# A hybrid decoder layer on one core: the low weight parts of the last down projection, made by ScalarE and an adding DMA

## The chip, the cores and the metric

The kernel runs on one core of a Trainium2 chip. TensorE (PE) multiplies matrices into PSUM, VectorE (DVE), ScalarE (ACT) and GpSimd (POOL) work element by element, SyncE (SP) issues most DMAs, and 16 DMA engines move the bytes. The metric is the device time of one execution in microseconds, as the median of several runs. A row of the profile names an engine, the line of the kernel, the operation and the tiles (written tile, arrow, read tiles).

## The reference

One decoder layer over 512 tokens of width 1024: a half-step SwiGLU feed-forward, a pair of token mixers (sparse and dilated attention), a second half-step SwiGLU feed-forward, and a final RMS norm. The change lies in the second feed-forward:

```python
def swiglu(h, w_in, w_out):
    u, v = jnp.split(h @ w_in, 2, axis=-1)
    return (jax.nn.silu(u) * v) @ w_out
...
x = x + 0.5 * swiglu(rmsnorm(x, norm_ffn2[l]), ffn2_w_in[l], ffn2_w_out[l])
return rmsnorm(x, norm_final)
```

Here `w_out` has 2816 x 1024 float32 weights, and `silu(u) * v` has 512 x 2816 values.

## The kernel before

**Two parts for each operand.** Every float32 operand of a matmul is kept as a high part, rounded to the matmul's format (`F32R`), and a low part, the rest. A product is the sum of three passes: high by high, high by low, low by high. So each weight tile `w_raw` that lands in SBUF is turned into `w_hi` (ScalarE copies it with rounding, line 722, `act_split`) and `w_lo` (VectorE subtracts `w_hi` from `w_raw`, line 984, `dve_split`).

**Units and slots.** All weights come as units j = 0, 1, 2, ... of up to 128 x 2048 values (1 MB). `w_raw`, `w_hi` and `w_lo` have two slots each, and unit j lives in slot j % 2. SyncE loads a unit with two DMAs of 512 KB (line 543, `load`) once the low part of the unit two before is written, since the raw slot is then free. ScalarE writes `w_hi` once the unit has landed and PE is done with the unit two before (`release(j - 2)`). VectorE writes `w_lo` when ScalarE is done (`hi_ready`). PE begins with unit j when `lo_ready` says that both parts stand.

**The second down projection.** In the second feed-forward the product with `w_out` is made by `pe_natural_down` (from line 1450), with tokens as the PSUM rows. It takes 11 units d = 0 to 10 (`FT // 2`), each of two rows of 128 weights by 1024 columns. For each unit PE goes through four token tiles, two halves of the columns, two weight rows and three passes: 48 matmuls of 128 x 512 (lines 1473 to 1475). Unit 0 also adds the residual through 32 short transposes (line 1468). The units 0 and 1 have their parts made within the up projection's last steps. For the units 2 to 10 ScalarE runs a plain loop of `act_split` and VectorE a plain loop of `dve_split`; neither has other work between them. GpSimd's program has ended by then: its last instruction is the DMA that loads the final norm's gain (line 705). After the last unit, `act_final` and `dve_final` make the final norm and SyncE stores the output.

Of the kernel before, what the change touches and what calls it, by code (L numbers as in the profile page):

```python
# [26 lines left out]
ALU = mybir.AluOpType  # L27
ACT = mybir.ActivationFunctionType
AX = mybir.AxisListType
F32 = mybir.dt.float32  # L30
# [10 lines left out]
FT = FF // P  # L41
# [25 lines left out]
SLOT = 16 * P  # L67
# [34 lines left out]
def build(nc, x, positions, norm_ffn1, ffn1_w_in, ffn1_w_out, norm_mix, w_in, cmp_pos, cmp_w1, cmp_w2,  # L102
# [3 lines left out]
    with outer:  # L106
        def sem(name):
            return outer.enter_context(nc.semaphore(name))
# [138 lines left out]
        FFN2 = MIX0 + len(MU)  # L247
# [8 lines left out]

        landed = [sem("weights_landed_0"), sem("weights_landed_1")]
        hi_ready = sem("weight_hi_ready")
        lo_ready = sem("weight_lo_ready")
        part_landed = [sem(f"first_unit_part_landed_{h}") for h in range(3)]  # L260
        part_hi = sem("first_unit_part_hi_ready")
# [146 lines left out]
        def before_in_slot(j):  # L408

            return j - 2  # L410

        def release(j):

# [131 lines left out]
        def sync_ffn(sp, base, wi, wd, before=None):  # L545
            wi, wd = ktiles(wi[0]), ktiles(wd[0])
            k0 = base

            def up(i, s, wait):
                f = 2 * i + s  # L550
                if wait:
                    sp.wait_ge(lo_ready, k0 + f - 1)
                load(sp, None, (base + s) % 2,
                     [((0, KD, P), wi[:, :, bass.ds(f * P, P)]), ((KD * P, KD, P), wi[:, :, bass.ds(f * P + FF, P)])])

            if before:
                before()
            for s in range(1 if before else 0, 2):
                up(0, s, base > 0)
            with sp.Fori(1, FT // 2) as i:  # L560
                for s in range(2):
                    up(i, s, True)
            if base:
                for d in range(FT // 2):
                    sp.wait_ge(lo_ready, k0 + FT + d - 1)
                    load(sp, None, (base + FT + d) % 2,
                         [((i * D, 1, D), wd[:, 2 * d + i:2 * d + i + 1, :]) for i in range(2)])
                return
            with sp.Fori(0, KD) as m:
                for s in range(2):  # L570
                    sp.wait_ge(lo_ready, k0 + FT + 2 * m + s - 1)
                    load(sp, None, (base + s) % 2,
                         [((0, 6, P), wd[:, s * HALF:s * HALF + 6, bass.ds(m * P, P)]),
                          ((6 * P, 5, P), wd[:, s * HALF + 6:(s + 1) * HALF, bass.ds(m * P, P)])])
# [108 lines left out]
        @block.gpsimd  # L683
        def _(pl):
            for i, g in ((1, norm_mix[0]), (2, norm_ffn2[0]), (3, norm_final)):
                pl.dma_start(vec_rows[i * KD:i * KD + KD, :], g.rearrange("(m p) -> m p", p=P)).then_inc(vec_landed, 16)
            pl.dma_start(vec_rows[32:64, :], cmp_pos[0].rearrange("v (j r) d -> (v j) (r d)", r=2)).then_inc(vec_landed, 16)
            pl.wait_ge(x_landed[2], 16 * TT)
            pl.dma_start(cos_t[:, :].bitcast(I32), positions.broadcast_to([P, T])).then_inc(pos_landed, 16)
            pool_squares(pl, 1)  # L690
            pl.wait_ge(ffn_sems[0]["unit_done"], FU)
            pl.dma_start(mask[:, :], masks).then_inc(small_landed, 16)
            for kv, dst in enumerate(cmp_w1_tiles):
                pl.dma_start(dst, cmp_w1[0, kv].rearrange("(j q) h -> q j h", q=P)).then_inc(w1_landed, 16)
            pl.dma_start(w2[:, :, :], cmp_w2[0].rearrange("v h d -> h v d")).then_inc(small_landed, 16)
            nc.gpsimd.memset(k_cmp[:, :], 0.0)
            nc.gpsimd.memset(probs_t[:, :, :], 0.0).then_inc(padded, 1)
            for c in range(len(CH)):
                if c in ROPED:
                    pool_rope(pl, c)  # L700
                elif by_class(CH[c][3]):
                    pool_values_by_class(pl, c)
            pool_squares(pl, 2)
            pl.wait_ge(acc_done, KD * 3)
            pl.dma_start(gain_row[:, :, :].rearrange("p a c -> p (a c)"),
                         norm_final.rearrange("(a d) -> a d", a=1).broadcast_to([P, D])).then_inc(gain_row_landed, 16)

        def act_split(act, j, it=0):


            s, k = j % 2, j
            if j >= N_UNITS:
                return
            act.wait_ge(landed[s], landed_at[j] + 32 * it)
            if k >= 2:
                done, value = release(before_in_slot(j))
                act.wait_ge(done, value + 2 * it)  # L720
            w = width_of(j)
            nc.scalar.activation(w_hi[:, s, 0:w], w_raw[:, s, 0:w], ACT.Copy).then_inc(hi_ready, 1)  # L722

        def act_split_first(act, h):
            act.wait_ge(part_landed[h] if h < 3 else landed[0], 32)
# [250 lines left out]
        def dve_split(dve, j, it=0, half=None):  # L976

            s, k = j % 2, j
            if j >= N_UNITS:
                return  # L980
            w = width_of(j)
            c = slice(0, w) if half is None else slice(half * w // 2, (half + 1) * w // 2)
            dve.wait_ge(hi_ready, k + 1 + 2 * it)
            lo = V.tensor_tensor(w_lo[:, s, c], w_raw[:, s, c], w_hi[:, s, c].bitcast(F32), ALU.subtract)  # L984
            if half != 0:
                lo.then_inc(lo_ready, 1)
# [54 lines left out]
        def dve_ffn(dve, i, base, norm):  # L1041
            S = ffn_sems[i]

            def evac(f, s):
                dve.wait_ge(S["unit_done"], f + 1)
                V.tensor_tensor(tmp_a[:, :], ps[:, 2 * s, :], rstd_row[:, :], ALU.mult).then_inc(S["gate_scaled"], 1)  # L1046
                if not (isinstance(f, int) and f == 0):
                    dve.wait_ge(S["prod_lo"], f)
                V.tensor_tensor(tmp_b[:, :], ps[:, 2 * s + 1, :], rstd_row[:, :], ALU.mult).then_inc(S["value_scaled"], 1)
                dve.wait_ge(S["silu_ready"], f + 1)  # L1050
                dve.wait_ge(S["value_scaled"], f + 1)
                V.tensor_tensor(tmp_b[:, :], tmp_a[:, :], tmp_b[:, :], ALU.mult).then_inc(S["prod_ready"], 1)
                dve.wait_ge(S["prod_hi"], f + 1)
                V.tensor_tensor(tile_of(p_lo, f), tmp_b[:, :], tile_of(p_hi, f).bitcast(F32),  # L1054
                                ALU.subtract).then_inc(S["prod_lo"], 1)

            def residual(m0, it=0):
                v = KD * (norm + 1) + m0 + it
                dve.wait_ge(S["unit_done"], FT + 2 * (m0 + it + 1))
                V.scalar_tensor_tensor(out=tile_of(xT, m0 + it), in0=ps[:, 4 + m0 % 2, :], scalar=0.5,  # L1060
                                       in1=tile_of(xT, m0 + it), op0=ALU.mult, op1=ALU.add).then_inc(x_new, 1)
                dve_gain(dve, norm + 1, m0, it)

            dve_rstd(dve, norm)
            dve_split(dve, base + 2)
            dve_row(dve, norm)
            evac(0, 0)
            dve_split(dve, base + 3)
            evac(1, 1)
            if i == 0:  # L1070
                dve_rope_tables(dve, 0)
            with dve.Fori(1, FT // 2 - 1) as it:
                for s in range(2):
                    dve_split(dve, base + s + 2, it)
                    evac(2 * it + s, s)
            for s in range(2):
                dve_split(dve, base + FT + s)
                evac(FT - 2 + s, s)
                if i == 0:
                    dve_rope_tables(dve, 1 + s)  # L1080
            if i:
                for d in range(2, FT // 2):
                    dve_split(dve, base + FT + d)
                return
            with dve.Fori(0, KD // 2 - 1) as it:
                for ml in range(2):
                    dve_split(dve, base + FT + 2 * ml + 2, 2 * it)
                    dve_split(dve, base + FT + 2 * ml + 3, 2 * it)
                    residual(ml, 2 * it)
            for ml in range(2):  # L1090
                for h in range(2):
                    dve_split(dve, base + FU - 2 + 2 * ml + h)
                residual(KD - 2 + ml)
# [356 lines left out]
        def pe_natural_down(pe, base):  # L1450
            S = ffn_sems[1]
            for d in range(FT // 2):
                j, ends = base + FT + d, d == FT // 2 - 1
                sl = j % 2
                pe.wait_ge(lo_ready, j + 1)
                pe.wait_ge(S["prod_lo"], 2 * d + 2)
                if d == 0:
                    pe.wait_ge(x_doubled, 1)
# [419 lines left out]
```

## Time and profile before

| what | value |
|---|---|
| median of 3 runs | 1171.13 us (1170.54 to 1171.53) |
| span of the profiled execution, first to last instruction | 1170.0 us |
| PE busy in the span | 1155.9 us (99%) |
| VectorE busy | 553.7 us (47%) |
| ScalarE busy | 390.2 us (33%) |
| GpSimd busy | 159.2 us (14%) |
| mean granted TensorE clock | 0.997 of full speed |

The page lists no separate time of the profiled execution; its span is 1.1 us under the median of the runs, and that much lies around it. "Busy" is an average over stages with different limits, so what matters for a change in one stage is which wait ends last in that stage. "Landing" of a DMA is the moment when its semaphore shows it complete.

### The profile page before, as it was taken

How to read it: one execution, taken by the hardware profiler on the slowest of the kernel's cores; microseconds unless marked ns; L12 is line 12 of the kernel's file. 1: busy time of each engine (PE TensorE's matmuls, PEld its weight loads, DVE VectorE, ACT ScalarE, POOL GpSimd, SP SyncE). 2: the span in 40 equal slices, each digit the busy share in tenths (PEclk: the TensorE clock that was granted, in tenths of full speed). 3: DMA queues.
4: the chain of work that ended last, by engine and by line, in shares of the span. 5: the costliest groups of instructions: out<-in, count | busy, mean ns of one | idle time of the engine just before them, and what ended most of it. 6: DMA issues, size and time to landing. Idle time of an engine off the chain costs nothing.

```text
span 1170.0 us, 16754 instructions
## 1 busy us (share of the span) xinstructions
PE 1155.9 (99%) x6863; PEld 952.8 (81%) x6863; DVE 553.7 (47%) x834; ACT 390.2 (33%) x515; POOL 159.2 (14%) x190
## 2 busy tenths in 40 slices
PE   9999999999999999999999999999999999999997
PEld 6888888888888988877778888888888888888886
DVE  6544344463223466566776444553544434432113
ACT  6323323232223133443445422333532332321112
POOL 1000000000111472346770000021000000000000
PEclk9999999999999999999999999999999999999999
DMA  7332333323335931424132133333333233222221
GB/s 230 108 108 75 104 108 81 87 74 99 99 99 134 203 91 45 95 52 80 45 81 54 48 99 91 108 108 90 108 108 103 77 108 107 77 103 80 100 72 72
DMA packets 192229, 111.47 MB, mean 95 GB/s; under 512 B 31984, under 2 KB 186016, under 8 KB 192176
## 3 DMA queue, kind: packets, MB, share of 16 engines
q1 hardware_dynamic: 187616, 104.97, 33.0%
q0 software_dynamic: 4400, 5.61, 1.9%
q8 instruction: 39, 0.64, 0.2%
q10 hardware_dynamic: 160, 0.14, 0.0%
q14 instruction: 14, 0.11, 0.0%
HBM read 105.71 MB, written 2.10 MB: 92 GB/s over the span
## 4 chain that ended last, share of the span: by engine, by line
PE 95%; DVE 3%; issue 0%; DMA 0%; ACT 0%; SPq 0%; ACTq 0%; DVEq 0%
PE ps L1391 22%; PE ps L1392 21%; PE ps L1393 21%; PE ps L1547 3%; PE ps L1546 3%; PE ps L1548 3%; PE ps L1473 3%; PE ps L1474 3%; PE ps L1475 3%; PE ps L1625 2%; PE ps L1669 1%; PE ps L1698 1%; PE ps L1423 1%; PE ps L1425 1%; PE ps L1429 1%; PE ps L1644 1%
## 5 line engine op out<-in xcount | busy, mean ns | idle before, releaser
L984 DVE TENSOR_TENSOR w_lo<-w_raw,w_hi 128x2048 fp32r<-128x2048 f32 (+5 forms) x111 | 223.6, 2014 | 386.2 <-ACT w_hi L722 385.9
L1391 PE MATMUL ps<-xg_hi,w_hi 128*128 128x512 f32 x936 | 367.4, 393 | 0.0
L1393 PE MATMUL ps<-xg_hi,w_lo 128*128 128x512 f32 x936 | 364.4, 389 | 0.0
L1392 PE MATMUL ps<-xg_lo,w_hi 128*128 128x512 f32 x936 | 364.4, 389 | 0.0
L722 ACT ACTIVATE w_hi<-w_raw 128x2048 fp32r<-128x2048 f32 (+3 forms) x99 | 179.4, 1812 | 377.2 <-PE ps L1393 230.6
L1391 PEld LDWEIGHTS ps<-xg_hi,w_hi 128*128 128x128 f32 x936 | 175.7, 188 | 37.5 <-issue 1.6
L1393 PEld LDWEIGHTS ps<-xg_hi,w_lo 128*128 128x128 f32 x936 | 175.7, 188 | 36.6
L1392 PEld LDWEIGHTS ps<-xg_lo,w_hi 128*128 128x128 f32 x936 | 175.8, 188 | 35.7
L1473 PE MATMUL ps<-w_hi,p_hi 128*128 128x512 f32 x176 | 69.2, 393 | 0.0
L764 ACT ACTIVATE tmp_a<-tmp_a 128x512 f32<-128x512 f32 x44 | 27.8, 632 | 124.2 <-DVE tmp_a L1046 124.2
L1475 PE MATMUL ps<-w_hi,p_lo 128*128 128x512 f32 x176 | 68.6, 390 | 0.0
L1474 PE MATMUL ps<-w_lo,p_hi 128*128 128x512 f32 x176 | 68.5, 389 | 0.0
L1546 PE MATMUL ps<-p_hi,w_hi 128*128 128x512 f32 x176 | 68.5, 389 | 0.0
L1547 PE MATMUL ps<-p_lo,w_hi 128*128 128x512 f32 x176 | 68.5, 389 | 0.0
L1548 PE MATMUL ps<-p_hi,w_lo 128*128 128x512 f32 x176 | 68.5, 389 | 0.0
L646 POOL COPY sumsq<-square 128x512 f32<-128x512 f32 x2 | 1.5, 750 | 409.8 <-ACT square L753 409.8
L828 ACT ACTIVATE probs<-ps,stat 128x128 f32<-128x128 f32 (+2 forms) x64 | 32.9, 528 | 55.6 <-DVE stat L1171 55.4
L1054 DVE TENSOR_TENSOR p_lo<-tmp_b,p_hi 128x512 f32 (+1 forms) x44 | 30.5, 692 | 38.4 <-ACT p_hi L766 38.4
L1391 PE MATMUL ps<-slot,w_hi 128*128 128x512 f32 x112 | 43.7, 390 | 0.2 <-DVE xT L1374 0.2
L1392 PE MATMUL ps<-slot,w_hi 128*128 128x512 f32 x112 | 43.6, 389 | 0.0
L1393 PE MATMUL ps<-slot,w_lo 128*128 128x512 f32 x112 | 43.6, 389 | 0.0
L660 POOL DMA_DIRECT2D tmp_a<-pool x72 | 37.8, 532 | 39.9 <-DVE pool L1141 36.5
(221 smaller groups left out, 1369.5 us busy)
## 6 DMA issues: line engine op xcount, KB each, us to landing
w_raw<-in_ffn_w_in SPq DMA_DIRECT2D x86, 512.0 KB, 5.1
w_raw<-in_w_in SPq DMA_DIRECT2D x32, 512.0 KB, 5.2
w_raw<-in_ffn_w_out SPq DMA_DIRECT2D x22, 512.0 KB, 4.1
w_raw<-in_ffn_w_out SPq DMA_DIRECT2D x16, 384.0 KB, 3.5
w_raw<-in_w_in SPq DMA_DIRECT2D x24, 256.0 KB, 4.5
w_raw<-in_ffn_w_out SPq DMA_DIRECT2D x16, 320.0 KB, 4.0
w_raw<-in_w_out SPq DMA_DIRECT2D x8, 512.0 KB, 4.5
x_nat<-in_x SPq DMA_DIRECT2D x8, 256.0 KB, 4.8
```

The source lines that it names most:

```text
L660: pl.dma_start(tmp_a[at + i:at + i + 8, :], x[at + j:at + j + 8, :]).then_inc(swap_landed, 16)
L722: nc.scalar.activation(w_hi[:, s, 0:w], w_raw[:, s, 0:w], ACT.Copy).then_inc(hi_ready, 1)
L984: lo = V.tensor_tensor(w_lo[:, s, c], w_raw[:, s, c], w_hi[:, s, c].bitcast(F32), ALU.subtract)
L1391: mm(out, ah, bh, start=(first and i == 0), stop=False)
L1392: mm(out, ah, bl, start=False, stop=False)
L1393: last = mm(out, al, bh, start=False, stop=(final and i == len(pairs) - 1))
L1473: mm(bank, ph, wh, start=False, stop=False)
L1474: mm(bank, ph, wl, start=False, stop=False)
L1475: last = mm(bank, pl, wh, start=False, stop=(ends and i == 1))
L1546: mm(bank, ah, p_hi[:, f, :], start=(f == 0), stop=False)
L1547: mm(bank, ah, p_lo[:, f, :], start=False, stop=False)
L1548: last = mm(bank, al, p_hi[:, f, :], start=False, stop=(f == FT - 1))
```

## The change

For the units d = 2 to 10 of the second down projection (nine units, `SUMMED`) VectorE no longer makes the low part. ScalarE, after it has written `w_hi`, waits for its own result and writes minus `w_hi` into the `w_lo` slot. GpSimd waits for that (`minus_hi`) and issues a DMA from the raw slot into the `w_lo` slot that adds to what is there (`accum_op=ALU.add`), so that `w_lo` becomes raw minus high. Its landing (`lo_summed`, one semaphore for each slot) takes the place of `lo_ready` for PE and for SyncE's loads of units that reuse the raw slot.

```diff
+        minus_hi = sem("last_weights_minus_hi_ready")
+        lo_summed = [sem(f"last_weights_lo_summed_{s}") for s in range(2)]
...
+        SUMMED = [FFN2 + FT + d for d in range(2, FT // 2)]
+
+        def wait_low(eng, j):
+            if j in SUMMED:
+                eng.wait_ge(lo_summed[j % 2], 16 * (SUMMED.index(j) // 2 + 1))
+            else:
+                eng.wait_ge(lo_ready, j + 1)
...
                 for d in range(FT // 2):
-                    sp.wait_ge(lo_ready, k0 + FT + d - 1)
+                    wait_low(sp, k0 + FT + d - 2)
...
                          norm_final.rearrange("(a d) -> a d", a=1).broadcast_to([P, D])).then_inc(gain_row_landed, 16)
+            for n, j in enumerate(SUMMED):
+                pl.wait_ge(minus_hi, n + 1)
+                pl.dma_start(w_lo[:, j % 2, 0:SLOT], w_raw[:, j % 2, 0:SLOT], accum_op=ALU.add).then_inc(lo_summed[j % 2], 16)
...
             nc.scalar.activation(w_hi[:, s, 0:w], w_raw[:, s, 0:w], ACT.Copy).then_inc(hi_ready, 1)
+            if j in SUMMED:
+                act.wait_ge(hi_ready, j + 1)
+                nc.scalar.activation(w_lo[:, s, 0:w], w_hi[:, s, 0:w].bitcast(F32), ACT.Copy,
+                                     scale=-1.0).then_inc(minus_hi, 1)
...
             if i:
-                for d in range(2, FT // 2):
-                    dve_split(dve, base + FT + d)
                 return
...
-                pe.wait_ge(lo_ready, j + 1)
+                wait_low(pe, j)
```

## Rows read from the trace of the kernel before

**Rows 1.** The page: busy time of each engine; the chain that ended last, by engine.

```profile
PE 1155.9 (99%) x6863; PEld 952.8 (81%) x6863; DVE 553.7 (47%) x834; ACT 390.2 (33%) x515; POOL 159.2 (14%) x190
PE 95%; DVE 3%; issue 0%; DMA 0%; ACT 0%; SPq 0%; ACTq 0%; DVEq 0%
```

**Rows 2.** PE in order of time: start, duration (us); units 0 to 1, 1 to 2.

```profile
1053.55 0.39 PE L1475 MATMUL ps<-w_hi,p_lo 128*128 128x512 f32 x1
1053.78 0.40 PE L1473 MATMUL ps<-w_hi,p_hi 128*128 128x512 f32 x1
...
1064.46 0.39 PE L1475 MATMUL ps<-w_hi,p_lo 128*128 128x512 f32 x1
1064.68 0.39 PE L1473 MATMUL ps<-w_hi,p_hi 128*128 128x512 f32 x1
```

**Rows 3.** ACT in order of time: units 2, 3, 4 (in brackets idle time, releaser).

```profile
1054.04 1.92 ACT L722 ACTIVATE w_hi<-w_raw 128x2048 fp32r<-128x2048 f32 x1 [6.20 <-PE ps L1475]
1064.94 1.92 ACT L722 ACTIVATE w_hi<-w_raw 128x2048 fp32r<-128x2048 f32 x1 [8.98 <-PE ps L1475]
1075.82 1.92 ACT L722 ACTIVATE w_hi<-w_raw 128x2048 fp32r<-128x2048 f32 x1 [8.96 <-PE ps L1475]
```

**Rows 4.** DVE in order of time: units 2 and 3.

```profile
1055.99 2.29 DVE L984 TENSOR_TENSOR w_lo<-w_raw,w_hi 128x2048 fp32r<-128x2048 f32 x1 [8.94 <-ACT w_hi L722]
1066.89 2.29 DVE L984 TENSOR_TENSOR w_lo<-w_raw,w_hi 128x2048 fp32r<-128x2048 f32 x1 [8.61 <-ACT w_hi L722]
```

**Rows 5.** Busy time by stage: units 2 and 10.

```profile
core 0: us, PE busy (x) PEld busy (x) DVE busy (x) ACT busy (x) POOL busy (x), PEclk, DMA share, GB/s
1064.90:1075.80 10.90, 10.90 (x50) 9.02 (x49) 2.29 (x1) 1.92 (x1) 0.00 (x0) 1.00 0.28 96
1141.10:1152.00 10.90, 10.90 (x50) 9.03 (x49) 2.29 (x1) 1.92 (x1) 0.00 (x0) 1.00 0.00 1
```

**Rows 6.** POOL in order of time: its DMAs from 457 us, and its last instruction.

```profile
457.17 2.18 POOL L680 DMA_DIRECT2D v_dil<-v_stage  x4 [9.84 <-DVE v_stage L1134]
...
801.82 0.63 POOL L705 DMA_DIRECT2D square<-in_norm_final  x1 [0.30 <-POOL sumsq L649]
```

**Rows 7.** DVE in order of time: what POOL's DMA at 457 us waited for.

```profile
456.39 0.48 DVE L1134 TENSOR_SCALAR v_stage<-ps,rstd_col 128x256 f32<-128x256 f32 x1 [0.94 <-PE ps L1393]
```

**Rows 8.** DMA issues: engine, count, KB each, median us from issue to landing.

```profile
w_raw<-in_ffn_w_out SPq DMA_DIRECT2D x22, 512.0 KB, 4.1
out<-w_raw SPq DMA_DIRECT2D x3, 512.0 KB, 2.6
probs<-in_cmp_w POOLq DMA_DIRECT2D x1, 1024.0 KB, 9.2
v_dil<-in_cmp_w POOLq DMA_DIRECT2D x1, 1024.0 KB, 11.9
v_dil<-v_stage POOLq DMA_DIRECT2D x32, 32.0 KB, 1.8
square<-in_norm_final POOLq DMA_DIRECT2D x1, 512.0 KB, 4.1
```

**Rows 9.** DMA rate in 40 slices of 0.225 us, 1066 to 1075 us: one load.

```profile
GB/s 0 0 0 0 0 0 0 0 0 0 0 0 0 0 0 0 0 0 146 200 182 109 182 400 364 419 401 382 455 419 455 291 219 37 0 0 0 0 0 0
DMA packets 288, 1.05 MB, mean 117 GB/s; under 512 B 32, under 2 KB 32, under 8 KB 288
```

**Rows 10.** PE's waits, the longest: total us, times, longest us.

```profile
PE ps L1611 <- issue: 2.0, 1, 2.0
PE ps L1656 <- DVE probs L1221: 1.9, 1, 1.9
```

**Rows 11.** Busy time by stage around the wait of 1.9 us (columns as in rows 5).

```profile
469.00:470.00 1.00, 0.28 (x3) 0.29 (x4) 1.00 (x2) 0.00 (x0) 0.00 (x0) 1.00 0.00 0
470.00:471.00 1.00, 1.00 (x9) 1.00 (x7) 0.06 (x1) 0.00 (x0) 0.65 (x2) 0.57 0.00 0
471.00:472.00 1.00, 1.00 (x7) 1.00 (x6) 0.00 (x0) 0.64 (x1) 1.00 (x3) 0.50 0.14 47
472.00:473.00 1.00, 1.00 (x6) 1.00 (x6) 0.00 (x0) 0.39 (x1) 0.44 (x1) 0.50 0.16 53
473.00:474.00 1.00, 1.00 (x9) 1.00 (x8) 0.00 (x0) 0.00 (x0) 0.00 (x0) 0.73 0.09 31
```

## Prediction, made before the change was run

> **What bounds the kernel now.** I read the page first. PE is busy for 99% of the span and makes 95% of the chain that ended last; VectorE makes 3% of it and no DMA shows [rows 1]. So the question for a stage is only whether PE ever waits in it. The second down projection is a row of eleven units, and the view in order of time shows their joints: unit 0's last matmul starts at 1053.55 us and unit 1's first at 1053.78, unit 1's last at 1064.46 and unit 2's first at 1064.68 [rows 2]. The step across a joint, 0.22 to 0.23 us, is the step within a unit, so PE doesn't wait there, and a unit lasts 10.9 us.
>
> Next, what goes on under a unit. ScalarE starts unit 2's high part at 1054.04, when PE has let unit 0's slot go, and is done at 1055.96 [rows 3]. VectorE follows at 1055.99 and is done at 1058.28 [rows 4]. PE wants the unit at 1064.68, so the low part stands ready 6.4 us early. Both engines are idle for nearly 9 us in each unit [rows 3, 4], GpSimd does nothing and the DMA engines are 28% busy [rows 5]. The stage is bound by PE alone, with two slots: a unit's preparation has one unit of PE time, 10.9 us, and uses 4.2.
>
> **The change part by part.** *Removed:* nine VectorE subtractions of 2.29 us, 20.6 us of work. It is worth nothing: VectorE waits for ScalarE before each [rows 4] and PE doesn't wait for VectorE here. The end of the kernel doesn't gain either, because VectorE's last subtraction starts when PE still has a whole unit ahead of it.
>
> *Added on ScalarE:* nine passes of 128 x 2048. No row shows this one; the nearest is the high part, with the same shape and engine, at 1.92 us [rows 3]. The wait for its own result I take as the 0.03 us between ScalarE's end and VectorE's start [rows 3, 4], some 0.04 here. Unit 2's minus part is written at 1055.96 + 0.04 + 1.92 = 1057.92. Behind it on ScalarE stands only the next high part, 7 us later [rows 3], so nothing is held up.
>
> *Added on GpSimd:* nine DMAs. Its queue has been empty since 802.5 us [rows 6], and nothing stands behind them. Where a DMA on GpSimd waited for another engine, VectorE's write ended at 456.87 [rows 7] and the DMA was issued at 457.17 [rows 6]: 0.30 us. So unit 2's DMA is issued at 1058.22. With 0.05 us for PE to wake, it must land by 1064.63: **6.4 us from issue to landing**.
>
> *The price of that DMA* decides, and no row shows an adding DMA. Its parts: issue and landing cost what a small SBUF to SBUF copy from GpSimd costs, 1.8 us for 32 KB [rows 8], less 0.2 for its own bytes (an estimate, 32 KB at the 146 to 200 GB/s at which a burst begins [rows 9]) and plus 0.1 because a GpSimd DMA of 512 KB takes 0.63 us to issue where the small ones take 2.18 / 4 = 0.55 [rows 6]: 1.7 us. For the bytes, one unit's load of 1.05 MB shows both a best rate, about 410 GB/s in its full slices, and a mean one, 16 slices of 0.225 us = 3.6 us [rows 9]. One megabyte thus takes 2.6 to 3.6 us. *Bound from below:* if the addition costs the DMA engines nothing and the old contents come in for free, 1.7 + 2.6 = 4.3 us. *Bound from above:* the slowest 1 MB DMA that GpSimd issued, 11.9 us (it shared the engines with its sibling of 9.2) [rows 8]. *Taken:* the change names two operands of 1 MB, the raw weights and the old contents of `w_lo`, and both must come in before a sum goes out. I count two streams: 5.1 to 7.2 us, in the middle 6.1, so 1.7 + 6.1 = **7.8 us**.
>
> The Trainium skill says it too, in "Collectives: The Full Stack", section "The bandwidth ceiling: the fold count and why AG ≠ RS ≠ AR": a reduction by DMA runs at half the rate of a copy because two sources are read through the same ring; no run here shows that yet. The skill's "DMA: Bandwidth & Descriptors", section on the anatomy of a GpSimd DMA, fits 2.0 us plus the bytes over 436 GB/s. As an estimate from that page a copy of 1 MB would take 4.4 us and fit, and two streams 6.8 us, which would be 0.4 us late. The trace is above the fit: 512 KB from GpSimd took 4.1 us [rows 8] where it gives 3.2.
>
> *What being late costs.* The sum lands at 1058.22 + 7.8 = 1066.02 and PE starts unit 2 at 1066.07 instead of 1064.68: 1.4 us late. Unit 3's slot was let go by unit 1, whose time is unchanged, so its own chain ends 10.9 us after unit 2's, just when PE, now late itself, gets there: no second stall. Unit 4's slot is let go by unit 2, and the stall returns. So every second unit is late: 2, 4, 6, 8 and 10, **5 x 1.4 = 7.0 us**.
>
> *SyncE's loads:* seven loads (units 4 to 10) now wait for the sum. Unit 4's is issued near 1066.1 instead of 1058.3, lands about 4.1 us later [rows 8], at 1070.2, and is wanted by ScalarE after 1075.8 [rows 3]: hidden by over 5 us. Behind them on SyncE stand only the output stores. The load's bytes flow until about 1070.6 and unit 3's sum begins to move bytes near 1070.2, so they share some 0.4 us; what unit 3 loses there, unit 4's stall gives back, because unit 4's chain counts from unit 2. That DMA traffic slows PE itself is excluded by two units of equal length, one with the engines 28% busy and one with 0% [rows 5].
>
> The sum is made against the profiled span of 1170.0 us; the median of the runs is 1.1 us above it, and I add to that median: 1171.1 + 7.0 = 1178.1.
>
> **Rivals.** *The sum fits* (not slower). Place: the same joint. If issue to landing stays under 6.4 us, every cost above is hidden and the time stays 1171.1; up to 6.9 us it adds 5 x 0.5 = 2.4 us, 0.2%, about what a measurement of this kernel can tell from no change. For it: 512 KB from SBUF out to memory land in 2.6 us [rows 8], the one-stream price is 4.3 to 5.3 us, and even two streams at the best rate come to 6.8. Against: two operands, and a GpSimd DMA of 512 KB already took 4.1.
>
> *The adder is slow.* If the engines add at well under the copy rate, the DMA costs 9 us or more. At the upper bound, 11.9, each of five units is 5.5 us late: 27.5 us. Then PE's clock joins in: of two waits of 2.0 and 1.9 us [rows 10], the second was followed by a fall of the granted clock to 0.50 (1.2 GHz), and the four rows to 474 us lost 0.43 + 0.50 + 0.50 + 0.27 = 1.7 us of full speed [rows 11]. Five such falls add 8.5: 1171.1 + 36 = 1207. At 9 us it is 1171.1 + 5 x 2.6 = 1184, or 1192 with the clock. For it: GpSimd's 1 MB rows [rows 8]; against: those two shared the engines, and came in pieces from memory.
>
> *The change frees something after all* (faster). VectorE would have to be what ends a wait of PE in this stage. The joints show none [rows 2], so I see no way to more than 2 us.
>
> **How the numbers follow.** Two streams, 6.9 to 9 us: 0.40, so 1173.6 to 1184 with 1178 as its value. Fits or nearly: 0.33. Slow adder: 0.24. Faster: 0.03. Hence faster 0.03, within 0.2% 0.33, slower 0.64. The range has to reach down to no change and up to the slow adder's bound: 1170.3 to 1207, which leaves out the faster case and about half of what lies beyond the bound, some 0.1 in all.
>
> **What the profile after should show.** VectorE's line 984 has nine instructions fewer, ScalarE nine more of about 1.92 us, GpSimd nine DMAs with a landing time that settles the argument: under 6.4 us and the joints stay at 0.23 us; near 7.8 and units 2, 4, 6, 8 and 10 begin 1 to 2 us late on the sum's landing, the odd ones on time; above 9 and the granted clock falls in the stage. A stall at every unit, or at the loads, would make the account wrong, as would an issue on GpSimd that takes much longer than 0.6 us.

## The result, and the profile after

| | before | after |
|---|---|---|
| median of 6 runs each on one chip | 1170.94 us (1170.18 to 1172.56) | 1175.07 us (1174.11 to 1178.4) |
| span of the profiled execution | 1170.0 us | 1172.7 us |

The ratio is 1.0038, with a 95% interval of 1.0025 to 1.0051: slower, by 4.1 us between the medians, and by 2.9 to 6.0 us by the interval. The prediction was 1178.1, 7.0 us slower. The direction and the mechanism held, the size was too large.

The page of the kernel after, against [rows 1] and [rows 8]: busy time of each engine, the chain that ended last by engine, GpSimd's new line, the new DMA's issue (the last number is the median from issue to landing).

```profile
PE 1157.2 (99%) x6863; PEld 951.8 (81%) x6863; DVE 533.4 (45%) x825; ACT 407.5 (35%) x524; POOL 167.5 (14%) x199
...
PE 91%; DVE 3%; DMA 3%; ACT 2%; issue 2%; SPq 0%; POOL 0%; ACTq 0%; DVEq 0%; POOLq 0%
...
L719 POOL DMA_DIRECT2D w_lo<-w_raw x9 | 7.7, 857 | 339.1 <-ACT w_lo L738 339.1
...
w_lo<-w_raw POOLq DMA_DIRECT2D x9, 1024.0 KB, 7.0
```

VectorE has nine instructions and 20.3 us less, ScalarE nine and 17.3 us more, GpSimd nine and 8.3 us more. A DMA now stands in the chain that sets the end, where [rows 1] had none to speak of, and the sum lands 7.0 us after issue, where 6.4 was allowed.

PE's waits in the kernel after (total us, times, longest us):

```profile
PE ps L1488 <- DMA w_lo<-w_raw: 2.1, 5, 0.9
```

Five waits for nine sums. PE in order of time at the joint of units 1 and 2, which answers to the second pair of [rows 2]:

```profile
1063.28 0.39 PE L1490 MATMUL ps<-w_hi,p_lo 128*128 128x512 f32 x1
1064.07 0.50 PE L1488 MATMUL ps<-w_hi,p_hi 128*128 128x512 f32 x1 [0.40 <-DMA w_lo<-w_raw]
1064.41 0.40 PE L1489 MATMUL ps<-w_lo,p_hi 128*128 128x512 f32 x1
```

The step across the joint is 1064.07 - 1063.28 = 0.79 us instead of 0.23, so unit 2 is 0.56 us late. The idle time in brackets, 0.40, is counted from the end of a pipelined matmul and is shorter than the step shows; the lateness is read from the starts. The first step after the wait is 0.34 instead of 0.23: a restart costs 0.11 more.

ScalarE in order of time, against [rows 3]: each unit's high part starts when PE lets the slot go, so the distances between these starts are the lengths of PE's units.

```profile
1052.87 1.92 ACT L735 ACTIVATE w_hi<-w_raw 128x2048 fp32r<-128x2048 f32 x1 [6.20 <-PE ps L1490]
1054.82 1.92 ACT L738 ACTIVATE w_lo<-w_hi 128x2048 fp32r<-128x2048 f32 x1
1063.77 1.92 ACT L735 ACTIVATE w_hi<-w_raw 128x2048 fp32r<-128x2048 f32 x1 [7.03 <-PE ps L1490]
...
1075.34 1.92 ACT L735 ACTIVATE w_hi<-w_raw 128x2048 fp32r<-128x2048 f32 x1 [7.71 <-PE ps L1490]
...
1086.25 1.92 ACT L735 ACTIVATE w_hi<-w_raw 128x2048 fp32r<-128x2048 f32 x1 [7.04 <-PE ps L1490]
...
1097.70 1.92 ACT L735 ACTIVATE w_hi<-w_raw 128x2048 fp32r<-128x2048 f32 x1 [7.59 <-PE ps L1490]
...
1108.68 1.91 ACT L735 ACTIVATE w_hi<-w_raw 128x2048 fp32r<-128x2048 f32 x1 [7.11 <-PE ps L1490]
...
1120.76 1.92 ACT L735 ACTIVATE w_hi<-w_raw 128x2048 fp32r<-128x2048 f32 x1 [8.22 <-PE ps L1490]
```

The distances are 10.90, 11.57, 10.91, 11.45, 10.98 and 12.08 us: a unit of the old length, then one some 0.6 us longer, in turn, with 1.2 us at unit 6. GpSimd in order of time:

```profile
1057.04 0.89 POOL L719 DMA_DIRECT2D w_lo<-w_raw  x1 [255.75 <-ACT w_lo L738]
1067.93 0.86 POOL L719 DMA_DIRECT2D w_lo<-w_raw  x1 [10.00 <-ACT w_lo L738]
```

The minus part ends at 1054.82 + 1.92 = 1056.74 and the DMA is issued 0.30 us later, as [rows 6, 7] had it. Busy time by stage (columns as in [rows 5]), for the stretch with unit 6's joint and the one behind it:

```profile
1108.68:1120.76 12.08, 11.27 (x50) 9.33 (x51) 0.00 (x0) 3.83 (x2) 0.85 (x1) 1.00 0.67 175
1120.76:1131.64 10.88, 10.78 (x48) 8.61 (x46) 0.00 (x0) 3.83 (x2) 0.85 (x1) 1.00 0.76 193
```

The granted clock is 1.00 in the longest stall too, so what is lost is the waiting and the restart behind it. From ScalarE's first high part (1052.87, before 1054.04) to its pass at the stage's end (1157.32, before 1154.64) the profile counts 104.45 us against 100.60: 3.85 us more, which is the measured 4.1 but for a quarter of a microsecond. The two spans in the table differ by only 2.7 us because the profiled execution after happened to reach this stage 1.17 us earlier; runs of one kernel differ by as much.

### The profile page after: what moved, and what is told of

It reads as the page before. It is cut to its first block, busy times and chain, and to the rows that moved or that the text cites. A ratio compares the mean times of both kernels' runs of the same rounds, so it can differ in the third digit from the quotient of the medians.

```text
span 1172.7 us, 16763 instructions
## 1 busy us (share of the span) xinstructions
PE 1157.2 (99%) x6863; PEld 951.8 (81%) x6863; DVE 533.4 (45%) x825; ACT 407.5 (35%) x524; POOL 167.5 (14%) x199
## 4 chain that ended last, share of the span: by engine, by line
PE 91%; DVE 3%; DMA 3%; ACT 2%; issue 2%; SPq 0%; POOL 0%; ACTq 0%; DVEq 0%; POOLq 0%
PE ps L1406 22%; PE ps L1407 21%; PE ps L1408 21%; PE ps L1563 3%; PE ps L1561 3%; PE ps L1562 3%; DMA w_lo<-w_raw 2%; PE ps L1488 2%; PE ps L1490 2%; PE ps L1489 2%; PE ps L1640 2%; PE ps L1684 1%; PE ps L1713 1%; PE ps L1438 1%; PE ps L1440 1%
## 5 line engine op out<-in xcount | busy, mean ns | idle before, releaser
L1001 DVE TENSOR_TENSOR w_lo<-w_raw,w_hi 128x2048 fp32r<-128x2048 f32 (+5 forms) x102 | 203.1, 1991 | 308.3 <-ACT w_hi L735 308.1
L1406 PEld LDWEIGHTS ps<-xg_hi,w_hi 128*128 128x128 f32 x936 | 175.7, 188 | 37.5 <-issue 1.6
L719 POOL DMA_DIRECT2D w_lo<-w_raw x9 | 7.7, 857 | 339.1 <-ACT w_lo L738 339.1
L1406 PE MATMUL ps<-slot,w_hi 128*128 128x512 f32 x112 | 43.7, 390 | 0.2 <-DVE xT L1389 0.2
```

The costliest lines, as they stand in the source:

```text
L1406: mm(out, ah, bh, start=(first and i == 0), stop=False)
```

## The experiments

The theory: a unit's preparation has one unit of PE time, the adding DMA makes it about 0.6 us too long, and that is paid at every second unit. The rivals: traffic of the sums slows PE or the loads; the new ScalarE passes or the new queue cost time by themselves; any unit that is summed costs its share.

**A plain copy in place of the sum.** The low part becomes the raw weight, so the output is another.

```diff
-                pl.dma_start(w_lo[:, j % 2, 0:SLOT], w_raw[:, j % 2, 0:SLOT], accum_op=ALU.add).then_inc(lo_summed[j % 2], 16)
+                pl.dma_start(w_lo[:, j % 2, 0:SLOT], w_raw[:, j % 2, 0:SLOT]).then_inc(lo_summed[j % 2], 16)
```

> The DMA of the changed kernel without its addition: it copies the raw weights over the minus part, so the low part is the raw weight itself; everything else stays. Theory (the stall is the landing of a DMA that must read two streams; the changed kernel's sums land in 7.0 us where PE leaves about 6.4): one stream of 1 MB takes 2.6 us less, so landing falls to about 4.4 us, no joint is late and the time is that of before, 1171 us. Rival (the 7 us are a fixed cost of a 1 MB DMA issued by GpSimd, whatever it does): landing stays near 7.0 us, the units 2, 4, 6, 8 and 10 stay late and the time stays near 1175 us.

Measured: 1170.32 us, ratio 0.9999 (0.9989 to 1.0009). PE has no wait in the stage. The page's DMA issues of this kernel, and one issue on GpSimd in order of time:

```profile
w_lo<-w_raw POOLq DMA_DIRECT2D x9, 1024.0 KB, 4.2
```

```profile
1067.25 0.53 POOL L719 DMA_DIRECT2D w_lo<-w_raw  x1 [10.35 <-ACT w_lo L738]
```

The same megabyte without the addition lands in 4.2 us, is issued in 0.53 instead of 0.86, and is hidden with 2.2 us to spare. ScalarE's passes, GpSimd's wait and the new wait on the loads are all still there, and cost nothing.

**A third slot for the parts.** The high and low parts of units 2 to 10 go round three slots, the third in `xg_hi`, which is not needed any more; the sums are unchanged.

```diff
+        def parts_of(j):
+            d = j - FFN2 - FT
+            if d % 3 == 2:
+                return spare[:, 0, :], spare[:, 1, :]
...
+                    act.wait_ge(ffn_sems[1]["unit_done"], j - FFN2 - 2)
```

> High and low parts of the units 2 to 10 rotate through three slots (the third in the tile xg_hi, which has no reader any more in this stage); raw slots stay two, and every pass and adding DMA of the changed kernel stays. Theory (the cost is only that preparation must fit into one unit of PE time): a unit now has two units of time for it, so no joint is late and the time is that of before, 1171 us, with landings still at 7 us. Rival (the extra traffic and passes slow the stage or lie outside it): the time stays near 1175 us although no joint waits.

Measured: 1171.25 us, ratio 1.0001 (0.9992 to 1.0011), and no wait of PE in the stage. The page's DMA issues of this kernel:

```profile
w_lo<-w_raw POOLq DMA_DIRECT2D x6, 1024.0 KB, 8.3
```

The sums now land 6.9 to 11.4 us after issue, and PE notices nothing. The preparations no longer come at even distances, and some sums meet the loads: beside the two slowest, of 11.4 and 10.9 us, a whole unit's load of 1.05 MB moves, and beside those of about 7 us none. So all of the loss is the lateness against the two slots; traffic of the same sums, even crowded, costs PE nothing.

**The sum in two halves.** Minus part and sum are made in two halves of 1024 columns, so that the first sum runs under the second pass.

```diff
+                for c in (slice(0, w // 2), slice(w // 2, w)):
+                    nc.scalar.activation(w_lo[:, s, c], w_hi[:, s, c].bitcast(F32), ACT.Copy,
+                                         scale=-1.0).then_inc(minus_hi, 1)
...
+                for h in range(2):
+                    c = slice(h * SLOT // 2, (h + 1) * SLOT // 2)
+                    pl.wait_ge(minus_hi, 2 * n + h + 1)
+                    pl.dma_start(w_lo[:, j % 2, c], w_raw[:, j % 2, c], accum_op=ALU.add).then_inc(lo_summed[j % 2], 16)
```

> Minus part and adding DMA in two halves of 1024 columns, the first DMA issued when the first half is written. Theory (late by some 0.6 us at every second joint): the first half's bytes start to move about 0.9 us earlier, so the sum lands about 1 us earlier, no joint is late, and the time is within 0.5 us of before. Rival (the DMA engines add at a rate that the start doesn't change, or each DMA has a fixed cost of its own): two DMAs land no earlier than one, and the time is 1175 us or more.

Measured: 1172.93 us, ratio 1.0016 (1.0006 to 1.0025): it takes back over half of the loss, not all, so the theory's half microsecond is missed. The first half lands 4.6 us after issue and the second, which meets the first on the engines, 6.2; the chain ends 10.45 us after ScalarE's start, 0.2 before PE needs it. At unit 6 the second half took 7.7, and there PE waits (PE in order of time):

```profile
1109.67 0.50 PE L1491 MATMUL ps<-w_hi,p_hi 128*128 128x512 f32 x1 [1.21 <-DMA w_lo<-w_raw]
```

That makes unit 6 1.5 us longer, and unit 4 and the last stretch give some 0.25 each. A margin of 0.2 us is too thin for how much landings vary.

**Sums that nobody waits for.** VectorE makes the low parts again, as before; the minus passes and the adding DMAs run as in the change but write to unused room, and only SyncE's loads wait for them.

```diff
-                pl.dma_start(w_lo[:, j % 2, 0:SLOT], w_raw[:, j % 2, 0:SLOT], accum_op=ALU.add).then_inc(lo_summed[j % 2], 16)
+                pl.dma_start(spare[:, j % 2, :], w_raw[:, j % 2, 0:SLOT], accum_op=ALU.add).then_inc(lo_summed[j % 2], 16)
...
+                for d in range(2, FT // 2):
+                    dve_split(dve, base + FT + d)
```

> VectorE makes the low parts as in the kernel before and PE waits for it; ScalarE's minus passes and the adding DMAs run as in the changed kernel, but into the unused tile xg_hi, and only SyncE's loads wait for them. Theory: the work itself costs nothing, only PE's wait does, so 1171 us with every joint at 0.23 us. Rival (traffic in SBUF or the later loads slow PE, or the extra DMAs lengthen the execution outside the span): 1172 to 1175 us.

Measured: 1170.56 us, ratio 0.9998 (0.9988 to 1.0008), with units of 10.88 us and no wait of PE. The page's DMA issues of this kernel:

```profile
xg_hi<-w_raw POOLq DMA_DIRECT2D x9, 1024.0 KB, 7.0
```

The same nine sums at the same price beside the same work: everything that the change adds costs nothing except PE's wait for the landing. That VectorE works or rests here makes no difference.

**Only the even units, and only the odd ones.** `SUMMED` is cut to units 2, 4, 6, 8, 10, or to 3, 5, 7, 9 (`range(3, FT // 2, 2)`); VectorE makes the others.

```diff
-        SUMMED = [FFN2 + FT + d for d in range(2, FT // 2)]
+        SUMMED = [FFN2 + FT + d for d in range(2, FT // 2, 2)]
...
+                    if base + FT + d not in SUMMED:
+                        dve_split(dve, base + FT + d)
```

> ScalarE and the adding DMA make the low parts of the units 2, 4, 6, 8 and 10 alone; VectorE makes those of 3, 5, 7 and 9 as before. Theory (with two slots a late even unit makes room for the odd one after it, so only every second joint is late): the five even joints stay late by 0.56 us each, and the sixth unit by 1.2, so the time is that of the whole change, 3.5 to 4 us over before. Rival (each of the nine adding DMAs has its own price): five ninths of 4.1 us, 2.3 us over before.

> The same for the units 3, 5, 7 and 9 alone, VectorE makes the even ones. Theory: with no late even unit in front of them the odd joints, which were on time in the changed kernel, are now late by 0.56 us each: 4 x 0.56 = 2.2 us over before, so that the two parts of the change together cost more than the whole. Rival (odd units were on time because their DMAs are quicker): no joint late, the time of before.

Measured: even units alone 1174.62 us, ratio 1.0041 (1.0026 to 1.0056), the same as the whole change with four sums fewer. Odd units alone 1173.91 us, ratio 1.0024 (1.0015 to 1.0033). PE's waits of the two kernels, even first:

```profile
PE ps L1491 <- DMA w_lo<-w_raw: 2.4, 5, 1.0
```

```profile
PE ps L1491 <- DMA w_lo<-w_raw: 1.6, 4, 0.4
```

In the whole change the odd units cost nothing, but alone they cost 2.8 us in four waits. Alone they are 3.6 and 2.8 us; together not 6.4 but 4.1. The profiles, from ScalarE's first high part to its pass at the stage's end, give 4.0 and 2.8 us alone and 3.85 together. The loss isn't a property of a unit: whichever comes first is late, and the next is covered by that lateness.

**The sum issued 2.1 us later.** GpSimd fills 128 x 2048 of unused room before each DMA, 1.80 us and 0.31 for its own result.

```diff
+                nc.gpsimd.memset(xg_hi[:, 0:4, :].bitcast(F32), 0.0).then_inc(delayed, 1)
+                pl.wait_ge(delayed, n + 1)
```

> GpSimd clears an unused 128 x 2048 tile before each adding DMA; a pass like it took 1.83 us in the kernel before, with the waits about 1.95. Theory: the five even joints are late by 0.56 + 1.95 = 2.5 us, five times that is 12.6 us over before, and 3 us more at unit 6 or where the clock falls once. Rival 1 (every joint pays): 9 x 1.95 + 4.1 = 21.7 us over before. Rival 2 (waits of PE of 2.5 us drop the granted clock each time): 12.6 + 5 x 1.7 = 21 us over before, with a granted clock of 0.5 after each late joint; the joints tell the two apart.

Measured: 1187.16 us, ratio 1.0145 (1.0131 to 1.016), 16.1 us more. PE still waits five times, at even units alone; four late units are 2.5 to 2.6 us longer, and unit 6 is 5.5. PE's waits, then busy time by stage (columns as in [rows 5]) at unit 2 and around unit 6, where the wait was 3.59 us:

```profile
PE ps L1493 <- DMA w_lo<-w_raw: 12.1, 5, 3.6
```

```profile
1066.00:1067.00 1.00, 0.47 (x2) 0.42 (x3) 0.00 (x0) 0.97 (x2) 0.00 (x0) 1.00 0.02 0
1067.00:1068.00 1.00, 1.00 (x6) 0.81 (x5) 0.00 (x0) 1.00 (x1) 0.00 (x0) 1.00 0.49 66
...
1116.00:1117.00 1.00, 0.47 (x2) 0.43 (x3) 0.00 (x0) 0.89 (x1) 0.06 (x1) 1.00 0.00 0
1117.00:1118.00 1.00, 1.00 (x5) 0.77 (x4) 0.00 (x0) 0.00 (x0) 1.00 (x1) 0.57 0.40 53
1118.00:1119.00 1.00, 1.00 (x4) 0.81 (x3) 0.00 (x0) 0.00 (x0) 0.75 (x1) 0.50 0.84 319
```

A delay of 2.1 us at nine DMAs costs 2 us at five units; the clock joins in once, where the wait was longest. That is the theory, with 12.6 us and some 3 for unit 6; each rival asked for over 20.

**The raw weights added twice, one after the other.** The low part becomes twice the raw weight minus the high part.

```diff
+                for done in (added_once, lo_summed[j % 2]):
+                    pl.dma_start(w_lo[:, j % 2, 0:SLOT], w_raw[:, j % 2, 0:SLOT], accum_op=ALU.add).then_inc(done, 16)
+                    if done is added_once:
+                        pl.wait_ge(added_once, 16 * (n + 1))
```

> GpSimd adds the raw weights, waits, and adds them once more, so the low part is twice the raw weight minus the high part. Theory: the even joints are late by 0.56 + 7.1 = 7.7 us, and the clock falls at each of them, since PE idled 3.7 us at the end of the kernel before it fell there: 5 x (7.7 + 1.7) = 47 us over before; where an odd unit's first DMA shares the engines with an even unit's second one it is up to 60. Rival (every joint pays): 9 x 7.1 = 64 us and the clock on top, 80 us over before.

Measured: 1221.46 us, ratio 1.0437 (1.0421 to 1.0452), 50.4 us more, within the theory's 47 to 60. PE's waits, PE at unit 2 in order of time, and busy time by stage, first with the wait's end and then later:

```profile
PE ps L1492 <- DMA w_lo<-w_raw: 37.5, 9, 7.7
```

```profile
1071.48 0.80 PE L1492 MATMUL ps<-w_hi,p_hi 128*128 128x512 f32 x1 [7.70 <-DMA w_lo<-w_raw]
...
1072.49 0.63 PE L1494 MATMUL ps<-w_hi,p_lo 128*128 128x512 f32 x1
1072.92 0.63 PE L1492 MATMUL ps<-w_hi,p_hi 128*128 128x512 f32 x1
```

```profile
1070.00:1073.00 3.00, 1.52 (x4) 1.25 (x5) 0.00 (x0) 0.00 (x0) 0.00 (x0) 0.50 1.10 218
1080.00:1090.00 10.00, 9.71 (x43) 7.70 (x43) 0.00 (x0) 3.83 (x2) 0.85 (x1) 1.00 0.75 197
```

After 7.7 us of waiting PE steps by 0.43 us instead of 0.23 for a time, at a granted clock of 0.50 (1.2 GHz); in the stretch from 1080 us it is 1.00 again. All five even joints, with waits of 5.7 to 7.7 us, are followed by such slow steps. Here PE waits at the odd joints too, 3.2 of the 37.5 us: an odd unit's first sum runs beside an even unit's second one and lands 9.1 to 9.7 us after issue, so an odd unit is on time only as long as the preparations don't hold each other up. The two sums together take over 14 us, more than the slow rival's bound of 11.9, and they cost what it described: late joints and a fallen clock.

**Half of each unit.** The first 1024 columns go by minus pass and adding DMA, the other 1024 by VectorE.

```diff
+                pl.dma_start(w_lo[:, j % 2, 0:SLOT // 2], w_raw[:, j % 2, 0:SLOT // 2], accum_op=ALU.add).then_inc(lo_summed[j % 2], 16)
...
+                    dve_split(dve, base + FT + d, half=1)
```

> The first 1024 columns of each low part by ScalarE's minus pass and the adding DMA (512 KB), the other 1024 by VectorE's subtraction; PE waits for both. Theory (a price of two streams and a fixed part): a single adding DMA of 512 KB lands in about 4.5 us, so the sum stands some 8 us after ScalarE's start where 10.6 are there; no joint is late, not that of unit 6 either, and the time is that of before, 1171 us. Rival (an adding DMA has a large fixed price): it lands in over 6 us and the even joints stay close to late.

Measured: 1171.59 us, ratio 1.0001 (0.9991 to 1.0011), no wait of PE. The page's DMA issues of this kernel:

```profile
w_lo<-w_raw POOLq DMA_DIRECT2D x9, 512.0 KB, 4.5
```

A sum of half the size fits, and is no faster than before. None of these kernels beats the kernel before, which fits a stage that PE alone bounds.

## Why the prediction came out as it did

**What held.** The stage was bound by PE with two slots. Taking VectorE's 20.6 us away gained nothing, as the run in which VectorE worked and the sums ran too shows: 1170.56 us. The terms ahead of the landing were right: the minus pass 1.92 us (1.92), ScalarE's wait for itself 0.03 (0.04), GpSimd's wake 0.30 (0.30), PE's wake 0.04 (0.05). Issuing took 0.85 to 0.89 instead of 0.63, inside the landing time; that is the longer issue which the prediction had named as a sign against it, but the 0.2 us are too few to change the account. The loads on SyncE stayed hidden. Only units 2, 4, 6, 8 and 10 are late, and the runs with even and odd units alone show the reason that was given: a late unit hands the next one its lateness as time. That the time lay in the stated range, 1170.3 to 1207, says little, because the range went from no change to the slow adder's bound.

**Which term was mis-sized.** The price of the sum: 7.8 us predicted, 7.0 measured. The allowance of 6.4 makes the difference large: 7.8 - 6.4 = 1.4 late, against 0.56 measured. Five times 0.56 would be 2.8; the five late joints in the profile add 0.56, 0.44, 1.07, 0.46 and 0.41, in all 2.9, the restarts 5 x 0.11 = 0.55, together 3.5 of the 3.85. The 0.6 by which unit 6 exceeds the others lies in its landing: 7.6 us instead of 7.0. Restarts and unit 6 weren't in the prediction; without them the median would have been nearer to the 0.2% that a measurement can tell. That the whole came to over half of the 7.0 us is therefore partly luck: what was left out made up for some of what was counted too dear.

**What the sum's price is made of.** Three runs give it, if a fixed part f, a time s for each megabyte that is read, and the longer issue of 0.33 us add up: the copy 4.2 = f + s, the sum 7.0 = f + 0.33 + 2s, hence s = 2.47 and f = 1.73. The sum of 512 KB was then to take f + 0.33 + s = 4.53, and took 4.5. In this fit the bytes of a sum take 4.9 us. The queues' table of the page shows them more directly. Its rows for GpSimd's DMA queue (packets, MB, share of 16 engines' span), of the kernel after and then of the plain copy:

```profile
q0 software_dynamic: 5696, 15.05, 5.9%
```

```profile
q0 software_dynamic: 5696, 15.05, 4.0%
```

Packets and bytes are the same, the time on the engines isn't. Before, this queue had 1.9% of 1170.0 = 22.2 us, so a sum takes (5.9% of 1172.7 - 22.2) / 9 = 5.2 us of 16 engines and a copy (4.0% of 1168.2 - 22.2) / 9 = 2.7. What is left of the landing is then 1.8 us for the sum and 1.5 for the copy, 0.3 apart like their issues; the prediction had 1.7. The bytes are the part that was mis-sized: 5.2 us where I had taken 6.1, the middle of 5.1 to 7.2. Counted as two streams, they move at the best rate of [rows 9], about 410 GB/s, and not at the mean rate of a load from memory.

That the second share of time is the reading of the old contents isn't shown. The copy neither reads them nor adds, and the records have no packets for that reading, so engines that add at half the rate of a copy would look the same. The Trainium skill, in "Collectives: The Full Stack", section "The bandwidth ceiling: the fold count and why AG ≠ RS ≠ AR", says of a ring of cores that a reduction reads two sources through the same ring and so runs at half a copy's rate; the time of this sum's bytes agrees, 5.2 against 2.7, though its landing is only 7.0 against 4.2 because the fixed part isn't doubled. The estimate from the Trainium skill's "DMA: Bandwidth & Descriptors", section on the anatomy of a GpSimd DMA, was 4.4 and 6.8; measured are 4.2 and 7.0, nearer than the middle that I took.

**The rivals.** That the sum fits missed by 0.6 us of landing, and its wider form, up to 6.9 us and 2.4 us over before, by only 0.1; it would have been true of a one-stream price (the copy). The slow adder fell: 7.0 us, and the clock stays at 1.00 in the stage; its second half, that long waits bring the clock down, is seen when the sum is made longer. Nothing was freed.

**Open.** Unit 6's sum landed late in six kernels: 7.6 us in the change, with nobody waiting, with even units alone and for the first of two additions, 8.4 with the delay, and its second half 7.7 against 6.2; not with the plain copy (4.2) or the half (4.5). An instruction load of 16 KB on queue q8 lies in its stretch and none in unit 8's, where the sum took 6.9. The packet records show when it runs. In the delayed kernel it takes 0.90 us from 3.9 us after the issue, in the middle of the sum, and three packets of the sum come behind all the others, the last ending 1.46 us after them. The DMA rates of units 2 and 6 of that kernel, in slices of 0.28 us from 0.1 us ahead of the issue, show it: in the second row these three packets are the last three values of 30.

```profile
GB/s 0 0 0 0 0 325 148 148 325 0 472 0 443 30 266 207 30 443 0 472 0 443 30 0 0 0 0 0 0 177 59 133 310 443 399 354 428 443 443 340
```

```profile
GB/s 0 0 0 0 0 443 30 266 207 118 325 30 443 0 443 59 207 266 59 384 30 443 30 0 30 0 0 30 0 0 0 0 0 0 103 89 162 310 413 428
```

In the change the load's record begins only as the sum's last packet ends, 0.45 us after the others. Beside the copy the load begins 3.7 us after the issue, with the bytes done at 3.8, and beside the half at 4.4, with the bytes done at 4.2. So late landings go with a load that meets the sum's bytes. That the load is the cause is argued from this, and wasn't tried by itself.

## What to carry to other kernels

In a pipeline of two slots a preparation chain has exactly one unit of compute time; measure the whole chain against it, since a chain that is too long by d costs d at every second unit, as long as the chains don't meet on the DMA engines, and one that fits costs nothing. Price an adding DMA as a fixed part and two streams, and judge it by the margin that is left: at 0.2 us of margin one slow landing came through, with a third slot or half the size none did. Work taken from an engine for which the bound engine never waits is worth nothing, as 20.3 us of VectorE's were here.

## What the hardware showed that I had not expected

An adding DMA moves as many packets and bytes in the records as a copy of the same size, and holds the engines 1.9 times as long (5.2 against 2.7 us a megabyte); GpSimd also needs 0.86 us to issue it, against 0.53 for the copy, and as long (0.86) for a sum of 512 KB.

The granted clock follows waits less simply than [rows 10, 11] suggested. There a wait of 1.9 us stood ahead of a fall to 0.50; in the delayed kernel a wait of 2.27 us at unit 2 left the clock at 1.00, and the one of 3.59 us at unit 6 was followed by 0.50. So the five falls that the slow rival charged at its lower price, with joints 2.6 us late, would have been too many; at its bound, 5.5 us late, they would not, since each wait of 5.7 to 7.7 us in the kernel with two additions was followed by slow steps.
